# Router logits taken from the unnormed residual, the gate folded into the output weights, and two experts loaded ahead

**Trace summary.** How to read it: one execution, slowest core, us unless ns; L and a number is a source line. 1 busy time by engine, 2 the same in 40 slices (tenths; PEclk the granted TensorE clock), 3 DMA queues, 4 the chain that set the end, 5 groups by cost and what they waited for, 6 DMA issues and landing times.

```text
span 1158.4 us, 15405 instructions
## 1 busy us (share of the span) xinstructions
PE 995.8 (86%) x6060; PEld 506.9 (44%) x6060; DVE 451.9 (39%) x801; ACT 215.5 (19%) x410; POOL 124.4 (11%) x138
## 2 busy tenths in 40 slices
PE   4797999999999988899888999942699999999910
PEld 1585345555555444655456444421233333333300
DVE  5553110510104199958676222245022212222137
ACT  5300100011002320565464111110001000010011
POOL 1001000000000011200100122211000000000046
PEclk9898999999999999789899999975899999999965
DMA  9727740100101000007100010017977657647566
GB/s 386 275 81 221 190 145 8 55 30 27 54 1 55 0 2 3 2 1 301 63 1 1 10 45 36 37 55 285 377 282 298 241 194 300 235 173 306 211 222 249
DMA packets 47071, 158.11 MB, mean 136 GB/s; under 512 B 3178, under 2 KB 27770, under 8 KB 41507
## 3 DMA queue, kind: packets, MB, share of 16 engines
q1 hardware_dynamic: 32864, 98.09, 22.6%
q10 hardware_dynamic: 6628, 33.24, 7.5%
q0 software_dynamic: 7520, 25.95, 6.9%
HBM read 227.26 MB, written 21.23 MB: 215 GB/s over the span
## 4 chain that ended last, share of the span: by engine, by line
PE 80%; DVE 10%; DMA 3%; issue 3%; POOL 2%; ACT 2%; ACTq 0%; SPq 0%; DVEq 0%; POOLq 0%
PE psum L1404 17%; PE psum L1782 14%; PE psum L1701 10%; PE psum L1769 7%; PE psum L1400 7%; PE psum L1398 3%; PE psum L1616 2%; PE psum L1645 2%; PE psum L1757 2%; DMA region_d<-in_gate_up 2%; POOL region_a L521 2%; PE psum L1366 1%; PE psum L1658 1%; PE psum L1620 1%; ACT region_d L672 1%
## 5 line engine op out<-in xcount | busy, mean ns | idle before, releaser
L1404 PE MATMUL psum<-region_b,region_c 128*128 128x512 f32 x480 | 210.5, 597 | 0.0
L1404 PEld LDWEIGHTS psum<-region_b,region_c 128*128 128x128 f32 x480 | 90.7, 191 | 111.1 <-issue 110.4
L1782 PE MATMUL psum<-region_d,region_c 128*64 128x512 f32 x384 | 87.5, 609 | 8.8 <-DMA region_d<-in_gate_up 8.8
L1782 PE MATMUL psum<-region_a,region_c 128*64 128x512 f32 x384 | 86.8, 605 | 0.9 <-ACT region_c L740 0.9
L1701 PE MATMUL psum<-region_c,region_d 128*128 128x512 f32 x192 | 86.9, 596 | 0.0
L1400 PE MATMUL psum<-region_c,region_b 128*128 128x384 f32 (+1 forms) x256 | 83.6, 489 | 0.0
L1278 DVE TENSOR_TENSOR region_d<-region_d,psum 128x256 f32<-128x256 f32 x24 | 10.1, 421 | 164.4 <-ACT region_d L750 164.4
L1400 PEld LDWEIGHTS psum<-region_c,region_b 128*128 128x128 f32 x256 | 48.5, 190 | 34.2 <-issue 0.2
L1272 DVE TENSOR_TENSOR region_c<-psum,region_e 128x1024 f32<-128x1024 f32 x24 | 29.4, 1224 | 71.4 <-PE psum L1769 71.4
L750 ACT ACTIVATE region_d<-psum 128x256 f32<-128x256 f32 x24 | 9.2, 383 | 253.5 <-PE psum L1782 253.5
L1701 PEld LDWEIGHTS psum<-region_c,region_d 128*128 128x128 f32 x192 | 35.9, 190 | 43.7 <-issue 43.5
(11 more groups left out here) (339 smaller groups left out, 1254.5 us busy)
## 6 DMA issues: line engine op xcount, KB each, us to landing
region_a<-in_gate_up SPq DMA_DIRECT2D x24, 2048.0 KB
region_d<-in_gate_up SPq DMA_DIRECT2D x24, 2048.0 KB
region_a<-in_down ACTq DMA_DIRECT2D x24, 1024.0 KB
region_d<-in_down ACTq DMA_DIRECT2D x24, 1024.0 KB
region_d<-in_ada_w SPq DMA_DIRECT2D x16, 1024.0 KB, 7.1
y_d<-region_c ACTq DMA_DIRECT2D x24, 512.0 KB, 3.0
region_c<-in_w_in SPq DMA_DIRECT2D x6, 1536.0 KB, 7.2
region_d<-in_x SPq DMA_DIRECT2D x4, 1024.0 KB, 10.3
```

Source lines behind the costliest of these rows:

```text
L1404: mm = pe.matmul(bank(u % WIN_BANKS), ring[:, k, m * P:(m + 1) * P], hT[:, k, 512 * h:512 * h + 512], start=(k == 0), stop=(k == KD - 1))
L1782: mm = pe.matmul(bank(j % 2)[SUB * c:SUB * c + SUB], rowT[j % 2][:, k, SUB * c:SUB * c + SUB], wgu[2 * (j % 2) + c][:, k], start=(k == 0), ...
```

**Timings so far.**

| what | value |
|---|---|
| median of three runs | 1157.66 us (1148.7 to 1159.64) |
| profiled execution, its own time | 1160.24 us |
| its span in the trace | 1158.4 us |
| mean granted TensorE clock | 0.936 of full speed |
| TensorE busy | 995.8 us (86%) |
| VectorE busy | 451.9 us (39%) |
| ScalarE busy | 215.5 us (19%) |
| 726 to 760 us: TensorE busy, its clock, DMA share | 33.61 of 34 us, 1.00, 0.08 |
| 775 to 800 us: TensorE busy, its clock, DMA share | 2.24 of 25 us, 0.50, 0.41 |
| 800 to 830 us: TensorE busy, its clock, DMA share | 16.82 of 30 us, 0.67, 1.00 |
| 830 to 900 us: TensorE busy, its clock, DMA share | 70.00 of 70 us, 1.00, 0.78 |

**Computes.**

```python
        mix = jnp.concatenate([o_fox, o_s5, o_hgrn], axis=-1) @ w_out[layer]
        x = x + g_m * mix
        h = rms_norm(x, norm_ffn_w[layer]) * (1 + sc_f) + sh_f
        x = x + g_f * moe_ffn(h, router_w, router_b, moe_w_gate[layer], moe_w_up[layer], moe_w_down[layer])
...
def moe_ffn(h, router_w, router_b, w_gate, w_up, w_down):
    logits = (t @ router_w + router_b).astype(F32)
    probs = jax.nn.softmax(logits, axis=-1)
...
    for e in range(N_EXPERTS):
        hid = jax.nn.silu(t @ w_gate[e]) * (t @ w_up[e])
        y = y + combine[:, e:e + 1] * (hid @ w_down[e]).astype(F32)
```

**Change tried.** The output weights are scaled on VectorE just after the attention loop, by the branch norms and by the gate at once (`fold`), so that a projected tile is added straight to the residual, in two halves. The residual `x2` itself is transposed and multiplied by router weights that GpSimd has scaled by the norm weights and the modulation; the shift becomes a bias (`shift_w`, `route_b`), and the inverse norm is multiplied into the logits. `h2` is still made and written to DRAM for the experts, the last tile's after the logits. The first lane takes its runs from the end of the list, backwards, so it begins with expert 15, and the second lane begins with the first run. SyncE loads gate/up weights of experts 15 and 0 when attention is over, and after the routing loads them again only where that does not fit. The second tile's gate/up weights are issued without a wait on the rows; the down weights wait for them. Several scratch buffers lie elsewhere. The diff, without those buffers and the new constants:

```diff
@@ -131,6 +132,7 @@
     c[:, C_DIAG:C_DIAG + BLK] = p[:, None] % BLK == p[None, :BLK]
     c[:, C_HEADS:C_HEADS + P] = (p[:, None] // HG_D == p[None, :] // HG_D) / HG_D
     c[:, C_EPS] = EPS
+    c[:, C_SUB:C_SUB + SUBS] = np.r_[np.arange(SUBS - 1, 3 * RUN - 1, -1), np.arange(3 * RUN)]
     m = np.zeros((P, len(NARROW), BLK // 2), np.int32)
     s = p[:, None] % BLK
     for n, x in enumerate(NARROW):
...
+        wdn = [cut(r_, o, 2, D) for r_, o in ((ra, 10240), (rd, 10240), (ra, 4096), (rd, 4096))]
         rows = [cut(rc, D * i, D) for i in range(4)]
         rowT = [cut(rc, 4096 + D * i, KD, P) for i in range(2)]
         answer = [cut(rc, 6144 + D * i, D) for i in range(2)]
@@ -390,6 +393,10 @@
             sp.wait_ge(sem("cHg_ready"), len(HG_U))
             sp.dma_start(rc[:], A["w_out"]).then_inc(sem("w_out_in"), 16)
             sp.dma_start(x2, A["x"][0].rearrange("(i p) d -> p i d", p=P)).then_inc(sem("x2_in"), 16)
+            sp.wait_ge(sem("f_pv"), len(pairs))
+            sp.wait_ge(sem("fox_ss"), 2)
+            for c, e in ((0, NE - 1), (1, 0)):
+                sp.dma_start(wgu[c], A["gate_up"][e]).then_inc(sem("guessed_in"), 16)
             for i in range(NT):
                 sp.wait_ge(sem("h2_ready"), i + 1)
                 sp.dma_start(h2_d[i * P:(i + 1) * P], h2[i % 2]).then_inc(sem(f"h2_out{i % 2}"), 16)
@@ -399,11 +406,10 @@
 
             def load(t, j, r):
                 e = [sp.value_load(load_e[0:1, bass.ds(2 * t + c, 1)], min_val=0, max_val=NE - 1) for c in range(2)]
-                first = isinstance(t, int) and t < 2
+                first = isinstance(t, int) and t == 1
                 new = [None if first else sp.value_load(load_new[0:1, bass.ds(2 * t + c, 1)], min_val=0, max_val=1) for c in range(2)]
-                if isinstance(t, int) and t == 1:
-                    sp.wait_ge(sem("row_in0"), 16)
-                    sp.wait_ge(sem("weights_set"), 2)
+                if isinstance(t, int) and t == 0:
+                    sp.wait_ge(sem("guessed_in"), 32)
                 if not (isinstance(t, int) and t < 2):
                     sp.wait_ge(sem("moe_gu"), 4 * r + j - 1)
                 for c in range(2):
@@ -485,6 +491,18 @@
             pool.tensor_tensor(a2b, a2b, nfw, ALU.mult).then_inc(step("a2_mul"), 1)
             pool.wait_ge(step("a2_mul"), nth("a2_mul"))
             pool.tensor_tensor(a2b, a2b, nfw, ALU.add).then_inc(step("a2_ready"), 1)
+
+            for v, src in ((a2c, mod_d[4]), (b2c, mod_d[3]), (nfc, A["norms"][1])):
+                pool.dma_start(v, src.rearrange("(k p) -> p k", p=P), allow_slow_non_contiguous=True).then_inc(sem("cols2_in"), 16)
+            pool.wait_ge(sem("cols2_in"), 48)
+            pool.wait_ge(sem("late_in"), 16)
+            pool.tensor_tensor(shift_w, router_w, b3(b2c, NE), ALU.mult).then_inc(sem("route_w"), 1)
+            pool.tensor_tensor(a2c, a2c, nfc, ALU.mult).then_inc(sem("route_w"), 1)
+            pool.wait_ge(sem("route_w"), 2)
+            pool.tensor_tensor(a2c, a2c, nfc, ALU.add).then_inc(sem("route_w"), 1)
+            pool.wait_ge(sem("route_w"), 3)
+            pool.tensor_tensor(router_w, router_w, b3(a2c, NE), ALU.mult).then_inc(sem("route_w"), 1)
+
             def power(ss, r, n):
                 n_pow[0] += 1
                 pool.tensor_scalar(r, ss, 1.0 / n, EPS, ALU.mult, ALU.add).then_inc(sem("pool_rs"), 1)
...
@@ -698,14 +716,6 @@
                     square_fox(i - 1)
                 if (i, m) == (5, 0):
                     fox_power(0)
-                if 12 <= p < 12 + KD:
-                    k = p - 12
-                    if k == 0:
-                        act.wait_ge(sem("w_out_in"), 16)
-                        act.wait_ge(sem("late_in"), 16)
-                    last = act.activation(w_out[:, k], w_out[:, k], ACT.Copy, scale=wrow[:, k:k + 1])
-                    if k == KD - 1:
-                        last.then_inc(step("w_scaled"), 1)
             square_fox(NT - 1)
             fox_power(1)
 
@@ -715,19 +725,20 @@
                 act.wait_ge(sem("route_part"), i + 1)
                 if i >= 2:
                     act.wait_ge(sem("route_mm"), i - 1)
-                act.copy(parts[i % 2], bank(6 + i % 2)[:, 0:P]).then_inc(sem("route_sb"), 1)
+                act.copy(parts[i % 2], bank(6)[:, 0:P]).then_inc(sem("route_sb"), 1)
 
             for i in range(NT):
                 if i >= 1:
                     act.wait_ge(sem("ssq2"), i)
-                act.wait_ge(sem("x2_ready"), i + 1)
+                act.wait_ge(sem("x2_ready"), 2 * i + 2)
+                if i == 0:
+                    act.wait_ge(step("a2_ready"), nth("a2_ready"))
                 act.activation(sq2, x2[:, i], ACT.Square, accum_out=ssq2[:, i:i + 1]).then_inc(sem("ssq2"), 1)
-                act.wait_ge(sem("h2_tr"), i + 1)
-                if i >= 2:
-                    act.wait_ge(sem("route_part"), i - 1)
-                act.copy(h2T[i % 2][:, 0:4], bank(4).rearrange("p (k t) -> p k t", t=P)).then_inc(sem("h2T_act"), 1)
                 if i >= 1:
                     take_part2(i - 1)
+                if i < NT - 1:
+                    act.wait_ge(sem("x2_tr"), 2 * i + 1)
+                    act.copy(x2T[i % 2][:, 0:4], bank(4).rearrange("p (k t) -> p k t", t=P)).then_inc(sem("x2T_act"), 1)
             take_part2(NT - 1)
             act.wait_ge(step("rt_sub"), nth("rt_sub"))
             act.activation(rt[1], rt[0], ACT.Exp).then_inc(step("rt_exp"), 1)
@@ -768,8 +779,8 @@
                         act.dma_start(wdn[s], w, cond=new[c]).then_inc(sem(f"dn_in{s}"), 16)
 
             act.wait_ge(step("expert_ready"), nth("expert_ready"))
-            act.wait_ge(sem("gu_in0"), 16)
-            act.wait_ge(sem("gu_in1"), 16)
+            act.wait_ge(sem("gu_in2"), 16)
+            act.wait_ge(sem("gu_in3"), 16)
             load_down(0, 0)
             act.wait_ge(sem("weights_set"), 2)
             take_rows(0, 0)
@@ -1126,48 +1137,65 @@
                     fox_take(i - 1)
                 if (i, m) == (5, 2):
                     fox_scale(0)
+
+            dve.wait_ge(sem("w_out_in"), 16)
+            dve.wait_ge(sem("late_in"), 16)
+            dve.wait_ge(sem("mod2_in"), 64)
+
+            def fold(k):
+                dve.scalar_tensor_tensor(out=w_out[:, k], in0=w_out[:, k], scalar=wrow[:, k:k + 1], in1=gmb, op0=ALU.mult, op1=ALU.mult).then_inc(sem("w_ready"), 1)
+
+            fold(0)
+            fold(1)
             fox_take(NT - 1)
-
-
+            for k in range(2, KD):
+                fold(k)
             dve.wait_ge(sem("x2_in"), 16)
-            dve.wait_ge(sem("mod2_in"), 64)
-            dve.wait_ge(sem("f_pv"), len(pairs))
 
             def add_mix(i):
-                dve.wait_ge(sem("mix_mm"), i + 1)
-                if i >= 2:
-                    dve.wait_ge(sem("x2_ready"), i - 1)
-                dve.tensor_tensor(mix_t[i % 2], bank(2 * (i % 2), 2), gmb, ALU.mult).then_inc(sem("mix_taken"), 1)
-                dve.wait_ge(sem("mix_taken"), i + 1)
-                dve.tensor_tensor(x2[:, i], x2[:, i], mix_t[i % 2], ALU.add).then_inc(sem("x2_ready"), 1)
-
-            fox_scale(1)
-            add_mix(0)
-            for i in range(NT):
+                for n in range(2):
+                    dve.wait_ge(sem("mix_mm"), 2 * i + n + 1)
+                    v = x2[:, i, 512 * n:512 * n + 512]
+                    dve.tensor_tensor(v, bank(2 * (i % 2) + n), v, ALU.add).then_inc(sem("x2_ready"), 1)
+
+            def scale_h2(i):
                 dve.wait_ge(sem("rstd2"), i + 1)
                 dve.wait_ge(step("a2_ready"), nth("a2_ready"))
                 if i >= 2:
                     dve.wait_ge(sem(f"h2_out{i % 2}"), 16 * (i // 2))
-                    dve.wait_ge(sem("h2_tr"), i - 1)
                 dve.scalar_tensor_tensor(out=h2[i % 2], in0=x2[:, i], scalar=rstd2[:, i:i + 1], in1=a2b, op0=ALU.mult, op1=ALU.mult).then_inc(sem("h2_mul"), 1)
-                if i + 1 < NT:
-                    add_mix(i + 1)
-                dve.wait_ge(sem("h2_tr"), i + 1)
+
+            add_mix(0)
+            fox_scale(1)
+            for i in range(NT - 1):
+                scale_h2(i)
+                add_mix(i + 1)
+                dve.wait_ge(sem("x2_tr"), 2 * i + 2)
                 if i >= 2:
                     dve.wait_ge(sem("route_part"), i - 1)
-                dve.tensor_copy(h2T[i % 2][:, 4:8], bank(5).rearrange("p (k t) -> p k t", t=P)).then_inc(sem("h2T_dve"), 1)
+                dve.tensor_copy(x2T[i % 2][:, 4:8], bank(5).rearrange("p (k t) -> p k t", t=P)).then_inc(sem("x2T_dve"), 1)
+                if i == 0:
+                    dve.wait_ge(step("bias_mm"), nth("bias_mm"))
+                    dve.tensor_reduce(route_b, bank(7)[:, 0:P].rearrange("p (k e) -> p e k", e=NE), AX_X, ALU.add).then_inc(step("bias_read"), 1)
+                    dve.wait_ge(step("bias_read"), nth("bias_read"))
+                    link(dve.tensor_tensor(route_b, route_b, router_b, ALU.add))
```

(129 more changed lines are left out.)

**Predicted.** It took a serial latency chain between the last projection and the gapless expert tiles as the bound. Sooner gather 5.6, weight wait 8.8 and faster second tile 1.1 summed to 15.5 us: 1142 us, between 1135 and 1150.

**Outcome.** The edit saved 0.99% of the run time.

The changed kernel takes 1144.91 us (median of 14 runs, 1141.94 to 1151.02) against 1158.88 us (14 runs) before. The measured ratio is 0.9901, with a 95% interval of 0.9883 to 0.9919; the quotient of the two medians is 0.988, so the gain is 1.0 to 1.2%, and single runs of one kernel lie up to 13 us apart. The profiled execution took 1147.35 us, its span is 1145.5 us, 12.9 us shorter than that of the profiled execution before.

A forecast was written before the change was run, and what follows sets the result against it.

The forecast's parts named there:

- The tail of the last tile: From the last projection to the logits, 13.6 us before: without the norm an estimated 5.6 us remain, 8 saved.
- The routing gets 2.4 us longer: Routing on VectorE: the last h2 scaling (1.28 us, partly under the exponential) and about eight small operations at 0.2 us.
- The gather starts 5.6 us sooner: Row gather after the routing: starts about 5.6 us sooner, from 8 us saved before the logits and 2.4 given back.
- The wait of 8.79 us for the second tile's weights goes: TensorE before the second expert tile: gate/up loads start at about 781, need some 12 us, so the idle time vanishes.
- The second tile at 7 to 8 us instead of 9.56: Second expert tile's matmuls may run faster because no idle precedes them; counted as 1.1 us in the sum.
- Attention gains little: Output-weight scaling moves to VectorE, eight passes of about 1.28 us; ScalarE had slack there, so little is won.
- The way to a slower kernel: Expert tile stream: coinciding expert changes stall for 4 MB loads, about 10 us each; three give 1172 us; slower 0.04.

**Why the prediction was right in the sum and wrong in some of its terms.**

The change won 14.0 us by the medians (1158.88 to 1144.91), where 15.5 us and a time of 1142 us had been forecast. In the traces 12.6 us of it lie in one stretch, from the end of the last projection to the end of the second expert tile's gate/up matmuls (77.28 us before, 64.72 after), and they have two causes of like size. The routing starts 8.9 us sooner, because the router no longer waits for the norm of the last tile. And TensorE no longer stands 8.79 us for the second tile's weights, because the first tile's are loaded ahead of the routing. With the early loads taken out, and the second tile's loads waiting for the rows again, the kernel took 1150.9 us; with only the last tile's router put behind its norm again, 1149.9 us. The stretch grew by 6.3 and 6.1 us in these two runs, together 12.4 of its 12.6 us. By the medians of the whole time the two cost 6.0 and 5.0 us, 11.0 of 14.0; no run places the other 3 us, and the folded gate and the new lane order were not undone alone.

- *The tail of the last tile: 8 us saved, as the router takes the unnormed residual.* Right: from the projection's end to the logits 13.60 us became 4.69, 8.9 saved.
- *The routing gets 2.4 us longer.* Too small: 26.02 us became 29.91, 3.9 longer. The term counted VectorE's own operations, which came to 2.1 us, and left out a neighbour, which cost the other 1.8. The last shift of h2 (2.34 us on GpSimd, from 764.30) used to run while VectorE waited; now it runs beside the routing, and a product of two SBUF operands took 2.10 us until GpSimd was done, where the same form takes 0.29. With that shift moved to VectorE the product took 0.29 us in the one execution of that kernel. The Trainium skill states the rule in "SBUF — State Buffer", section "Who interferes with whom": a VectorE instruction with two SBUF inputs contends with a GpSimd instruction that reads SBUF, and the later one waits for all of the other. The trace agrees: the product was done at 766.79 and GpSimd's shift at 766.64, while the reduction at 764.14 and the reciprocal at 764.45, with one SBUF input each, kept their 0.28 and 0.20 us.
- *The gather starts 5.6 us sooner.* Nearly: 5.0 us sooner after the projection's end (34.60 us instead of 39.62).
- *The wait of 8.79 us for the second tile's weights goes.* Right: TensorE waits 0.49 us there, and that for ScalarE's copy of the second tile's rows. But the times behind the step were off. The prediction had the loads start at about 781 us, with the expert list, and take some 12. The list was there at 780.94, but SyncE issued the first load only at 785.98, 5.0 us later, and the weights were there at 799.4, 13.4 us after that. The prediction's times give 793. That did no harm, since the second tile started only at 814.70.
- *What the prediction left out: the gather itself.* It was carried over at its old 6.2 us and took 8.3. With the second tile's loads held back until the rows were in, TensorE had the first rows after 4.8 us: the loads moved ahead run beside the gather, with the DMA share at 0.98, and cost it 3.5 us. In the kernel before, 4 MB of weights were in the queues too, but they had been issued 8.3 us ahead of the gather and not 5.7. The Trainium skill, "DMA: Bandwidth & Descriptors", section "Issuing engines are not separate DMA queues", says that transfers started by the scalar, sync and GpSimd engines run on the same 16 DMA engines and interleave; the traces agree, with 8.3 against 4.8 us.
- *The second tile at 7 to 8 us instead of 9.56.* Right, 7.09 us at a granted clock of 1.00, 2.5 us saved. The sum had counted only 1.1, less than its own 7 to 8 us give (1.6 to 2.6). But the first tile's matmuls, carried over at 8.81 us, took 9.95: after the idle time their first 5.1 us still ran at the granted clock of 0.50, the lower of its two levels.
- *Attention gains little.* About 1 us: one of the eight scalings of the output weights, 1.13 us at 580.67, had lain on the chain of the kernel before behind two table loads, and the step with it took 7.53 us there and 6.50 after. But the projection behind it grew by about as much, from 122.46 to 123.61 us, where the prediction had put nothing; 0.9 us of that are the bias product and the router work of one more tile, which now lie between its matmuls.
- *The way to a slower kernel, expert changes that fall together in the new lane order*, did not show with this input: from the second tile's gate/up matmuls to the end 323.71 us instead of 323.51, and TensorE was busy without a gap from 830 to 1000 us in both kernels.

So the counted terms summed to 15.5 us and the stretch gave 12.6. It is made up of 5.0 us from the earlier gather (8.9 less 3.9), 8.3 from the weight wait (8.79 less 0.49) and 2.5 from the second tile at full clock, less 2.1 for the slower gather and 1.1 for the slower first tile. The steps that failed are the size of the routing term, short by 1.5 us, and the two durations that had been carried over unchanged, the gather and the first tile, off by 2.1 and 1.1 us. Together with the 0.5 us of short wait they took 5.2 us from the forecast. The tail and the second tile gave 2.3 us more than was counted, so part of the nearness of the sum is luck.

**What to carry to other kernels.**

Here a chain in which mostly one engine works at a time lies between two streaming phases. A step taken off it reaches the end, but not in full: what it frees starts sooner and meets what was apart before. With the router put behind the last tile's norm again, the logits came 8.3 us later and the stretch grew by 6.1 us. So ask of each operation that is moved which engine and which transfers it will now run beside, and price those too. And before a load is put off or drawn ahead, look who waits for it in program order: ScalarE, waiting for the next tile's weights, held back this tile's copy, and TensorE stood idle for 17.73 us.

**What was not expected of the hardware.**

- A 0.29 us product on VectorE lasted 2.10 us beside a 2.34 us addition on GpSimd, while operations with one SBUF input ran at their usual speed.
- TensorE had the first indirect gather of 128 rows of 4 KB after 4.8 us with no weights in the queues, and after 6.0, 6.2 and 8.3 us with 4 MB of weights issued 9.2, 8.3 and 5.7 us ahead of it (the kernel without the early loads, the kernel before, the changed kernel).
- SyncE needed 5.0 us from the expert list to its first real load, with two conditional loads passed over on the way; before, with four fewer register reads ahead of it and no load passed over, the first load was issued 1.6 us after the list. How the 5.0 us divide was not tried.
